# SSD stage of a hybrid decoder layer on eight cores: the sample-state product at the slot's end, and VectorE's masked decay and C-times-decay products behind the late part of the preceding chunk

### What is the reference?

```python
acum = jnp.cumsum(la, axis=2)
decay = jnp.exp(jnp.where(mask, acum[l] - acum[s], -jnp.inf))
cb = einsum('bclgn,bcsgn->bclsg', cm, bm)
y_diag = einsum('bclsg,bclsgr,bcsgrp->bclgrp', cb, decay, xd)
states = einsum('bclgn,bclgr,bclgrp->bcgrpn', bm, exp(acum[-1] - acum), xd)
h[c+1] = h[c] * exp(acum[-1]) + states          # over the chunks
y_off = einsum('bclgn,bcgrpn,bclgr->bclgrp', cm, h_enter, exp(acum))
ys = (y_diag + y_off + D * x) * silu(z)
```

### Which lines change?

Two pieces are cut out of their functions and called later. On TensorE the sample product leaves `late_pe` and is called at the end of the slot, behind the last fills. On VectorE, MT and Ce of chunk K + 1 leave `early_dve` and are called behind `late_dve(K)`; the sample add leaves `late_dve` and is called behind the slot's last raws.

```diff
@@ late_pe
         mm.then_inc(sem("yd"), 1)
+
+    def sample_pe(K):
+        g, q, tt, i, off, T = chunk(K)
+        n = 16 * g + q - 1
+        S = ps[7]
         if q:
             pe.wait_ge(sem("bm"), n + 1)
             pe.wait_ge(sem("hT"), n + 1)
@@ ssd_pe, end of the slot
                     conv_pe(V, 3)
                     conv_pe(V, 4)
+                sample_pe(K)
@@ early_dve
                           in1=bc6(tab[:T, q, 6 * g:6 * g + 6], 64), op=ALU.mult).then_inc(sem("xd"), 1)
+
+    def masked_dve(K):
...
         dve.wait_ge(sem("dec"), K + 1)
         dve.wait_ge(sem("cb"), K + 1)
@@ late_dve, behind the gate
+    def sample_dve(K):
...
         if q:
             dve.wait_ge(sem("ssb"), n + 1)
             dve.wait_ge(sem("hsc"), n + 1)
@@ ssd_dve
         early_dve(0)
+        masked_dve(0)
@@ ssd_dve, slot
                 late_dve(K)
+                if K + 1 < 68:
+                    masked_dve(K + 1)
                 if go and i == 0:
                     raw_dve(V, 2)
                     if m == 3:
                         raw_dve(V, 3)
                 elif go and i == 1 and m == 4:
                     raw_dve(V, 4)
+                sample_dve(K)
```

More of the change, by code:

```diff
@@ L1141, in early_dve @@
                           in1=bc6(tab[:T, q, 6 * g:6 * g + 6], 64), op=ALU.mult).then_inc(sem("xd"), 1)
+    def masked_dve(K):
+        g, q, tt, i, off, T = chunk(K)
+        U = 5 * g + tt
+        k2 = K % 2
         dve.wait_ge(sem("dec"), K + 1)
```

### What does the profiler show before the change?

The page is one execution under the profiler, slowest core; times in us unless marked ns, Lnnn a source line. Parts: engine busy times, 40 slices in busy tenths (PEclk is TensorE's granted clock), DMA queues, the critical chain, the costliest instruction groups (busy, mean ns, idle before and its releaser), DMA issues.

```text
span 2117.5 us, 32841 instructions; the slowest of 8 cores (2087.1 to 2117.5 us)
## 1 busy us (share of the span) xinstructions
PE 1742.7 (82%) x10555; PEld 930.7 (44%) x10580; DVE 1042.6 (49%) x2004; ACT 593.1 (28%) x989; POOL 457.4 (22%) x604
## 2 busy tenths in 40 slices
PE   3789999999746888878878663349969899999997
PEld 1345555554423544544445331115524445555544
DVE  1543333345564766766666736862133423333455
ACT  3321211114413544534535411120033211111144
POOL 4428860000001333323323314500000000000000
PEclk8999999999867999999989875569977789999999
DMA  8604240305232445434522374452230030303013
GB/s 190 120 2 85 80 90 3 63 1 130 93 57 44 107 101 109 106 81 103 118 63 79 78 158 109 103 114 76 89 75 0 1 76 1 60 1 61 1 55 110
DMA packets 108783, 158.38 MB, mean 75 GB/s; under 512 B 16362, under 2 KB 86026, under 8 KB 108236
## 3 DMA queue, kind: packets, MB, share of 16 engines
q1 hardware_dynamic: 79980, 98.93, 16.1%
q0 software_dynamic: 27808, 56.06, 15.9%
q10 hardware_dynamic: 832, 1.30, 0.2%
HBM read 169.25 MB, written 43.04 MB: 100 GB/s over the span
## 4 chain that ended last, share of the span: by engine, by line
PE 64%; DVE 13%; issue 8%; DMA 6%; ACT 5%; SPq 1%; DVEq 1%; POOLq 1%; POOL 1%; ACTq 0%
PE ps L409 13%; PE ps L388 10%; PE psD L416 6%; PE ps L416 6%; PE psD L388 5%; PE ps L765 4%; PE ps L793 4%; PE ps L1599 3%; PE ps L782 2%; DVE h L321 2%; PE ps L313 2%; DVE x L1167 1%; DMA x<-xT 1%; DMA arena<-esc 1%; PE psD L1599 1%
## 5 line engine op out<-in xcount | busy, mean ns | idle before, releaser
L409 PE MATMUL ps<-h,arena 128*128 128x464 bf16 (+1 forms) x1760 | 371.0, 356 | 46.9 <-DVE h L321 46.9
L438 ACT ACTIVATE arena<-ps 128x464 f32<-128x464 f32 (+1 forms) x220 | 114.5, 522 | 700.0 <-PE ps L409 699.8
L409 PEld LDWEIGHTS ps<-h,arena 128*128 128x128 bf16 x1760 | 176.0, 101 | 203.8 <-issue 64.4
L388 PE MATMUL ps<-arena 128*128 128x464 bf16 (+1 forms) x1171 | 243.4, 351 | 7.7 <-DVE arena L470 6.3
L470 DVE TENSOR_TENSOR arena<-ps,arena 128x464 bf16<-128x464 f32 (+1 forms) x110 | 65.8, 598 | 321.9 <-PE ps L416 225.8
L454 DVE SCALAR_TENSOR_TENSOR x<-ps,x 128x464 f32<-128x464 f32 (+1 forms) x266 | 158.5, 598 | 54.6 <-PE ps L388 39.3
L470 DVE TENSOR_TENSOR arena<-psD,arena 128x464 bf16<-128x464 f32 (+1 forms) x110 | 65.7, 597 | 241.4 <-PE psD L416 219.6
L416 PE MATMUL ps<-h,arena 128*128 128x464 bf16 (+1 forms) x880 | 182.3, 352 | 0.0
L416 PE MATMUL psD<-h,arena 128*128 128x464 bf16 (+1 forms) x880 | 179.3, 348 | 0.0
L765 PE MATMUL ps<-h,arena 128*128 128x384 bf16 (+2 forms) x792 | 167.0, 364 | 3.2 <-DVE arena L1108 2.7
L388 PEld LDWEIGHTS ps<-arena 128*128 128x128 bf16 x1171 | 116.7, 100 | 110.6 <-issue 13.1
(11 more groups left out here) (293 smaller groups left out, 2449.4 us busy)
## 6 DMA issues: line engine op xcount, KB each, us to landing
arena<-escr SPq DMA_DIRECT2D x64, 192.0 KB, 3.5
arena<-ffn_wg POOLq DMA_DIRECT2D x20, 512.0 KB, 8.9
arena<-ffn_wu POOLq DMA_DIRECT2D x20, 512.0 KB, 10.8
arena<-ffn_wd POOLq DMA_DIRECT2D x20, 512.0 KB, 17.6
arena<-w_ssd POOLq DMA_DIRECT2D x32, 256.0 KB, 6.0
x<-xT SPq DMA_DIRECT2D x4, 1856.0 KB, 12.7
xscr<-x SPq DMA_DIRECT2D x4, 1856.0 KB, 7.2
yT<-x SPq DMA_DIRECT2D x8, 928.0 KB, 4.1
```

The costliest lines, as they stand in the source:

```text
L388: mm = pe.matmul(po[:, :w], wd_s[b][:, fc, dc * 128:(dc + 1) * 128], actb[T % 2][:, fc, :w], start=(fc == 0), stop=(fc == G - 1))
L409: mm = pe.matmul(pg[:, :w], wg_s[b][:, fc, kc * 128:(kc + 1) * 128], h[:, kc, t0:t0 + w], start=(kc == 0), stop=(kc == 7))
L438: act.activation(out=sg[n % 2][:, :w], in_=ps[n % 2][:, :w], func=AF.Silu).then_inc(sem("sgd"), 1)
```

### How long did it take before?

| | us |
|---|---|
| median of the runs (2 runs: 2095.86 and 2120.56) | 2108.21 |
| the profiled execution | 2118.57 |
| its span, slowest core (core 1; the cores lie between 2087.1 and 2117.5) | 2117.5 |
| TensorE busy in the span | 1742.7 |
| SSD slots, from about 690 to 1237 of the span | 547 |

### What did the forecast say?

In the SSD slots TensorE lacks 97.0 us, 90.5 of it waiting for VectorE's hT. Gains of 22 + 18 + 16 - 1 = 55 us on core 1, scaled to 50, lead from 2108.21 to 2058; range 2028 to 2098.

### Did it help?

New time over old: 0.9748, so faster.

The changed kernel takes 2061.44 us (median of 11 runs) against 2120.93 (10 runs of the kernel before, taken beside it). The ratio is 0.9748, 95% interval 0.9716 to 0.9781: faster, by 53 us (the two medians lie 59 us apart). The profiled execution went from 2118.57 to 2063.01. The slowest core is now core 0 (span 2062.0); core 1 went from 2117.5 to 2058.0.

A forecast was written before the change was run, and what follows sets the result against it.

The forecast's parts named there:

- The step from 55 to 50: Core 1's gain scaled by 82.7 / 90.5, since core 4, with the same span, waits less for hT: 50 us.
- The sum: Gains by kind of unit on core 1, 22 + 18 + 16 - 1 = 55 us, with TensorE's busy time unchanged.
- tt = 1 to 3, i = 1 and 2: In these slots hT comes sooner and its reader later, so the waits go entirely; 22 us over all groups.
- tt = 1 to 3, i = 0: In these twelve slots the wait only changes name to L818, ScalarE's second decay; their 3.9 us are not counted as gain.
- tt = 0: Waits at q = 1 and 3 go, q = 2 keeps some; 18 us taken of 24.4, possibly more from half-speed fills.
- tt = 4: Groups 0 to 2: conv0s lands 2.3 us later in the slot, yet 5.4 us a group are gained, 16 in all.
- The last unit: No fills to hide behind; hT is sooner by what the sample add is later: -1 us, between +3 and -4.
- The second rival: The conv0s load, issued behind the later sample add, eats the 16 us of tt = 4; 2072 us, chance 0.10.
- A product waits until GpSimd pauses: VectorE's MT and Ce, now beside two back-to-back GpSimd instructions, take about 2.1 us together instead of 1.67; 0.45 a slot.
- the fourth rival: MT and Ce take 1.74 us each in every slot, VectorE binds throughout: 22 us slower, 2130 us, chance 0.03.
- The third rival: Ring from chunk state through VectorE's work to sample add, 5.3 us, binds in half the slots; about 2085 us, chance 0.14.

The follow-up runs named there:

- e1: Changed kernel with VectorE's MT and Ce put back ahead of late_dve, so only the sample product and its add move; 2055.34 against 2093.9 us before, ratio 0.9815.
- e2: Changed kernel with the sample product back in late_pe and its add behind the gate, so only MT and Ce move; 2068.04 against 2093.9 us before, ratio 0.9872.
- e4: Changed kernel with ScalarE's second decay of a unit put ahead of the norm's two activations; 2033.19 us against 2093.9 for the kernel before, ratio 0.9702.
- e3: Changed kernel with the load of conv0s issued two units earlier, nothing else; 2026.83 us against 2093.9 for the kernel before, ratio 0.9669.
- e8: Kernel before the change with only the load of conv0s issued two units earlier; 2099.23 us against 2119.48, ratio 0.9920.
- e9: Changed kernel with three more 0.83 us GpSimd instructions between hT and htmp, groups 0 to 2; lowest run 2062.16 us against 2097.0 before, 0.983.
- e11: Changed kernel with six more small VectorE instructions ahead of each sample add, groups 0 to 2; lowest run 2080.39 us against 2113.88 before, 0.984.

### Why was the prediction right, and where its steps were off?

- *The sign and the size.* Forecast 50 us on the slowest core and 55 on core 1; measured 53 and 60. The step from 55 to 50, by core 4's smaller waits, was not borne out: in the profiled executions core 4 gained 62.6 us and core 1 59.5. And the size owes something to luck. The sum took no clock ("TensorE's busy time in the stage unchanged"), and 14.4 us of clock came in tt = 0, 3 and 4; it took 6.8 us too much for tt = 1 and 2. The mechanism, that TensorE's wait for hT is moved end for end, is shown by the two halves (e1, e2), each of which works alone and which overlap.
- *tt = 1 to 3, i = 1 and 2.* Right: no wait is left there.
- *tt = 1 to 3, i = 0.* Right that the wait goes to L818, wrong in size. "Twelve such slots, 3.9 us, are left out" takes them to be no worse than before. Before, they waited 3.9 us at L873 and 3.3 at L818; now 12.7 at L818, about 1.08 a slot, as ScalarE's chain shows in full once TensorE is sooner in the rest of the slot. That is 5.5 us lost where the sum had none; e4 shows the cause. It is part of why tt = 1 and 2 gave 9.7 where the waits of i = 1 and 2 there (0.61 + 1.45 = 2.06 in each of eight units) promised 16.5: 4.1 of the missing 6.8 us are this wait, 1.9 are the busy time that rose; why it rose was not traced.
- *tt = 0.* 28 for 18. The waits were well judged (0.9 to 1.6 left at q = 2, about 1.1 on one conv), but the clock was left at "it might be more": 7.2 us of the 28 are shorter busy time, in one unit 22.28 us before and 20.97 after for the same 173 matmuls.
- *tt = 4.* From the first matmul of the unit to the first of the next, the three units gained 5.4, 5.0 and 7.8 us, where the walk had 5.4 each. The waits left were fewer than those named: 15.5 us on the raw read-out for 19, 3.4 on hT in i = 1 for 4.2, 2.5 on a later raw's read-out for 5.4, none on a later hT for 1.2, but 3.2 on L818, which was not named. The load was issued 2.5 us into the slot for 2.0 and took 8.4 to 9.8 us to land for 8.5 (core 0). With tt = 3 the three pairs gave 21.3 us, for 20 by the sum, but 7.2 of it is clock, which the sum had at nothing: right in amount, in part by luck.
- *The last unit.* -0.5 for -1: the chunk state's wait for the sample add went from 1.6 to 5.6 us, and the wait for hT from 5.75 to 1.7.
- *The second rival* was the nearest: e3 shows 17 us at stake. But e8 shows the same 17 in the kernel before; in the stage lengths it is 19.2 against 16.2, so the later issue by itself took back about 3 us in three groups, where it was priced at 2.3 us a group.
- *GpSimd.* "A product waits until GpSimd pauses" failed (e9). The price followed: 1.74 us for the two products against 1.67 before, not 2.1 (MT 0.85 for the forecast 1.3, Ce 0.90 for 0.6), and VectorE's busy time fell by 5.4 us where some 30 more were forecast; and the fourth rival's case, each product at 1.74, does not arise. The Trainium skill ("SBUF — State Buffer", "Who interferes with whom") speaks of a lock held for the whole instruction; e9's rows agree with that, one instruction at a time. I had read it as a lock held for a row of them.
- *The third rival's ring* exists: 4.4 us on L842 now, all in the last unit, and 11.7 with 1.6 us more a slot (e11). With a ring of 5.3 us and a slot of 7 it was rightly held unlikely to bind.

### What carries over to other kernels?

A wait between two engines can be covered from both ends, by making the producer sooner and by putting the consumer behind independent work; try each alone, for they overlap, and the second cost nothing here and gave more (39 us against 27). Before trusting the sum, follow each engine that the waiting one had been shielding: when TensorE's wait for VectorE went, ScalarE's chain and one DMA's issue place became the next waits, and mending these two brought another 30 us of the stage (36 by the ratios). And count the clock, unit by unit: where the granted clock had stood below its upper level, 7.2 us of busy time in tt = 0 and 7.2 in tt = 3 and 4 came back on top of the idle time; where it had stood at 1.00, nothing did.

### What did the runs show of the hardware?

- VectorE's SBUF products and GpSimd's instructions took turns: with five GpSimd instructions back to back, MT took 1.04 us and Ce 1.18 where they take 0.55 alone, and GpSimd's went from 0.83 to 1.01 each.
- Small VectorE instructions (128x128, bf16) took 0.17 us each in a row of twenty (3.33 us for 20) and 1.05 us for a row of six in one slot of e11, but over all 306 of them in e11 0.26 us each (80.6 us), single ones up to 1.55; why was not traced.
- The load of 120 KB for conv0s took 7.6 to 8.7 us in the kernel before and 8.4 to 9.8 after, against a median of 3.9 and 4.4 us for the 192 KB loads of the sample states in the kernel before. Issued two units earlier, it took 5.1 to 5.9 us in the kernel before (e8) and 6.3 to 10.7 in the changed one (e3), so the time hangs on more than the size; what else was not tried.
- TensorE stood at a granted clock of 1.00 in tt = 1 and 2 of the kernel before, with waits of at most 1.5 us a slot, and at 0.89 to 0.94 in tt = 0, where waits of 1.4 to 3.1 us stand in three slots running. After the change one wait of 0.9 to 1.6 us was left there in three of the four units, with another of 1.1 in one of them, and the clock was 1.00.
